# Two pairs of gain rows loaded through the weight ring instead of a buffer of their own

**Profiler page.** How to read it: one execution, slowest core, us unless ns; L and a number is a source line. 1 busy time by engine, 2 the same in 40 slices (tenths; PEclk the granted TensorE clock), 3 DMA queues, 4 the chain that set the end, 5 groups by cost and what they waited for, 6 DMA issues and landing times.

```text
span 1383.7 us, 19352 instructions
## 1 busy us (share of the span) xinstructions
PE 1322.7 (96%) x7972; PEld 1137.2 (82%) x7972; DVE 922.2 (67%) x1463; ACT 640.7 (46%) x975; POOL 69.3 (5%) x44
## 2 busy tenths in 40 slices
PE   7999999999999999999999998999998998899998
PEld 3687898988888888766888887989898987688886
DVE  5267766576655557554665557999999655665555
ACT  1432333455444445444644455444355535555553
POOL 0021000000200024000020001000000000000000
PEclk9999999999999999999999999999999999999999
DMA  8333100066565536231656554644543352355540
GB/s 299 133 111 120 32 1 1 31 213 228 190 208 191 187 123 223 98 106 61 213 186 209 192 192 135 199 152 154 183 139 125 115 197 96 114 196 197 192 169 31
DMA packets 151976, 205.49 MB, mean 149 GB/s; under 512 B 5552, under 2 KB 125488, under 8 KB 151760
## 3 DMA queue, kind: packets, MB, share of 16 engines
q1 hardware_dynamic: 151888, 204.25, 44.7%
HBM read 203.19 MB, written 1.05 MB: 148 GB/s over the span
## 4 chain that ended last, share of the span: by engine, by line
PE 76%; DVE 17%; ACT 4%; issue 2%; DMA 0%; DVEq 0%; SPq 0%; ACTq 0%
PE PS L554 14%; PE PS L508 12%; PE PS L509 11%; PE PS L510 11%; PE PS L555 7%; DVE PH L2470 4%; PE PS L854 4%; DVE WW L1909 4%; PE PS L749 2%; ACT WW L1335 1%; PE PS L891 1%; PE PS L910 1%; PE PS L917 1%; PE PS L693 1%; DVE PA L2174 1%
## 5 line engine op out<-in xcount | busy, mean ns | idle before, releaser
L1909 DVE TENSOR_TENSOR WW<-RG,WW 128x2048 fp32r<-128x2048 f32 x164 | 380.9, 2338 | 142.1 <-ACT WW L1335 141.6
L1335 ACT ACTIVATE WW<-RG 128x2048 fp32r<-128x2048 f32 x164 | 311.1, 1907 | 44.8 <-PE PS L510 41.4
L554 PE MATMUL PS<-AHL,WW 128*128 128x512 f32 x880 | 313.5, 400 | 2.3 <-DVE AHL L1948 1.8
L555 PE MATMUL PS<-AHL,WW 128*128 128x256 f32 x880 | 247.3, 281 | 0.0
L508 PE MATMUL PS<-AHL,WW 128*128 128x256 f32 x784 | 227.3, 290 | 10.6 <-DVE AHL L1954 6.9
L509 PE MATMUL PS<-AHL,WW 128*128 128x256 f32 x784 | 223.8, 285 | 0.0
L510 PE MATMUL PS<-AHL,WW 128*128 128x256 f32 x784 | 223.5, 285 | 0.0
L554 PEld LDWEIGHTS PS<-AHL,WW 128*128 128x128 f32 x880 | 166.0, 189 | 43.8 <-issue 2.0
L555 PEld LDWEIGHTS PS<-AHL,WW 128*128 128x128 f32 x880 | 166.8, 189 | 1.2
L508 PEld LDWEIGHTS PS<-AHL,WW 128*128 128x128 f32 x784 | 152.3, 194 | 14.6 <-issue 13.2
L509 PEld LDWEIGHTS PS<-AHL,WW 128*128 128x128 f32 x784 | 152.5, 195 | 0.5 <-issue 0.2
(11 more groups left out here) (324 smaller groups left out, 1816.4 us busy)
## 6 DMA issues: line engine op xcount, KB each, us to landing
RG<-in_ffn_w_in SPq DMA_DIRECT2D x44, 1024.0 KB, 5.2
RG<-in_w_ff SPq DMA_DIRECT2D x32, 1024.0 KB, 5.6
RG<-in_w_in SPq DMA_DIRECT2D x30, 1024.0 KB, 5.2
RG<-in_ffn_w_down SPq DMA_DIRECT2D x22, 1024.0 KB, 4.9
RG<-in_w_rkv SPq DMA_DIRECT2D x12, 1024.0 KB, 5.6
RG<-in_moba_w_qkv SPq DMA_DIRECT2D x12, 1024.0 KB, 7.9
RG<-in_w_o SPq DMA_DIRECT2D x4, 1024.0 KB, 7.8
RG<-in_wx_kv SPq DMA_DIRECT2D x4, 1024.0 KB, 5.4
```

The source lines that it names most:

```text
L554: e.matmul(PS[b][:, :].rearrange("p (a t) -> p a t", a=2), wh, AHL[:, :, k * 256:k * 256 + 256], start=k == 0, stop=False)
L555: return e.matmul(PS[b][:, 256:512], wl, AH[:, k * 256:k * 256 + 256], start=False, stop=k == 7)
L1335: s.activation(WH[hi_n % NW], ring(SPLIT[hi_n]), ACT.Copy, bias=0.0, scale=1.0).then_inc(s_hi, 1)
L1909: v.tensor_tensor(WL[lo_n % NW], ring(SPLIT[lo_n]), WH[lo_n % NW].bitcast(F32), ALU.subtract).then_inc(s_lo, 1)
```

**Timings so far.**

| what | value |
|---|---|
| time, median of 3 runs | 1385.15 us (1384.62 to 1385.54) |
| profiled execution | 1385.54 us, span 1383.7 us |
| TensorE busy (PE) | 1322.7 us, 96% of the span |
| VectorE busy (DVE) | 922.2 us, 67% |
| ScalarE busy (ACT) | 640.7 us, 46% |
| GpSimd busy (POOL) | 69.3 us, 5% |
| rounded copy of one piece, line 1335 | 1907 ns mean, x164 |
| remainder of one piece, line 1909 | 2338 ns mean, x164 |
| product of gate and up at 353.15 us, line 2056, GpSimd idle | 0.69 us |
| GpSimd's four operations of `h_out(0)` | start at 345.40, 358.72, 369.14, 379.17 us |
| GpSimd's four operations of `h_out(2)` | start at 693.48, 706.48, 716.90, 726.94 us |

**Task.**

```
for i in range(2):                     # 0: RWKV-7 time mix, 1: MoBA attention
    h = rwkv7_time_mix(x, ...) if i == 0 else moba_attention(x, ...)
    x = layer_norm(ALPHA * x + h, ln_mix_g[i], ln_mix_b[i])
    x = layer_norm(ALPHA * x + swiglu_ffn(x, ffn_w_in[i], ffn_w_down[i]), ln_ffn_g[i], ln_ffn_b[i])

def layer_norm(x, g, b):
    return (x - mean(x)) * rsqrt(var(x) + 1e-5) * g + b

def swiglu_ffn(x, w_in, w_down):       # 1024 -> 2 x 2816 -> 1024
    gate, up = split(x @ w_in, 2)
    return (silu(gate) * up) @ w_down
```

**Patch.** The gains and biases of layer norms 0 and 2 become ring pieces `ln0` and `ln2`, each in the list behind `u1` of its feed-forward (so ahead of `d0`). SyncE loads them with `gains()` into a ring buffer, where before it loaded them at the same place of its program into `GB`; `GB` and its semaphore go. The ring piece is released when GpSimd is done with it (`s_lh`). GpSimd's four operations wait for the splits of u0, g1, u1 and d0, where before they waited for d1, u3, d2 and u4 (counts `f0d1` + 1, 3, 5, 7).

```diff
--- before.py
+++ after.py
@@ -104,6 +104,8 @@
     for j in range(n + 1):
         if j < n:
             out += [f'f{f}{u}{j}' for u in units]
+            if j == 1 and f < 2:
+                out.append(f'ln{2 * f}')
         if j >= 1:
             out.append(f'f{f}d{j - 1}')
     return out
@@ -118,10 +120,10 @@
         + [f'ao{j}' for j in range(4)] + [f'co{j}' for j in range(4)] + [f'mx{j}' for j in range(4)]
         + ['xq0', 'xq1', 'xo0', 'xo1'] + ffn_names(2, 16, 'u') + ['nfin'])
 MEMW = ['mkA', 'mkB', 'mvA', 'mvB']
-RAW = EARLY + MEMW + ['ln1', 'ln3', 'kiwi', 'nfin']
+RAW = EARLY + MEMW + ['ln0', 'ln1', 'ln2', 'ln3', 'kiwi', 'nfin']
 SPLIT = [n for n in RING if n not in RAW]
 W = {n: i for i, n in enumerate(SPLIT)}
-PARTS = {'g2': 2, 'gn': 2, 'ln1': 2, 'ln3': 2, 'kiwi': 2}
+PARTS = {'g2': 2, 'gn': 2, 'ln0': 2, 'ln1': 2, 'ln2': 2, 'ln3': 2, 'kiwi': 2}
 SLOT, LANDED, BEFORE = {}, {}, {}
 _held, _sum = {}, [0] * 5
 for _i, _n in enumerate(RING):
@@ -173,7 +175,6 @@
             return ctx.enter_context(nc.semaphore(n))
 
         s_vo, s_ao, s_go = sem("dve_own"), sem("act_own"), sem("pool_own")
-        s_gb = sem("mix_gains_in")
         s_vec0, s_x1 = sem("mu_in"), sem("xT1_in")
         s_vec, s_x, s_mem, s_cst, s_p2, s_xres, s_out = (
             sem(n) for n in ("vec_in", "xT_in", "mem_in", "const_in", "w2a2_in", "x_in", "out_done"))
@@ -227,7 +228,7 @@
 
         FREED = {'lora': (s_lora, 2), 'g1': (s_lora, 4), 'v00': (s_vp, 2), 'v01': (s_vp, 4), 'v10': (s_vp, 6), 'v11': (s_vp, 8),
                  'mkA': (s_mkv, 2), 'mkB': (s_mkv, 4), 'mvA': (s_mkv, 6), 'mvB': (s_mkv, 8), 'g2': (s_gt, 4), 'gn': (s_gtg, 2), 'sel': (s_se, 10),
-                 'ln1': (s_lh, 2), 'ln3': (s_sq, 8), 'kiwi': (s_kim, 1)}
+                 'ln0': (s_lh, 1), 'ln1': (s_lh, 2), 'ln2': (s_lh, 3), 'ln3': (s_sq, 8), 'kiwi': (s_kim, 1)}
         for j in range(4):
             FREED[f'k{j}'], FREED[f'r{j}'] = (s_kr, 2 * j + 1), (s_kr, 2 * j + 2)
         for n_, w_ in W.items():
@@ -325,7 +326,6 @@
         GTf = v3(PF[:, 0:1024], 512)
         HTf = v3(PF[:, 1024:2048], 512)
 
-        GB = PH[:, 4096:6144]
         take = area(PH, 0)
         QQ = take(2048).rearrange("p (k t) -> p k t", k=8)
         KK = take(2048).rearrange("p (k t) -> p k t", k=8)
@@ -405,12 +405,7 @@
                         for u, un in enumerate(units):
                             piece(f'f{f}{un}{j}', wcols(w_in, u * 256 * n + 256 * j, 256))
                         if j == 1 and f < 2:
-                            if f == 0:
-                                d.wait_ge(s_yy, 8)
-                            else:
-                                d.wait_ge(s_pv, 16)
-                            for g_, h in ((a['lnmg'], 0), (a['lnmb'], 1)):
-                                d.dma_start(GB[:, 1024 * h:1024 * h + 1024], g_[f:f + 1, :].broadcast_to([128, 1024])).then_inc(s_gb, 16)
+                            gains(f'ln{2 * f}', a['lnmg'][f:f + 1, :], a['lnmb'][f:f + 1, :])
                     if j >= 1:
                         piece(f'f{f}d{j - 1}', wcols(w_down, 0, 1024, 2 * (j - 1), 2))
 
@@ -2662,18 +2657,15 @@
             g.memset(SS, 0.0).then_inc(s_zero, 1)
             def h_out(q):
 
-                gains = ring('ln1') if q == 1 else GB
-                if q == 1:
-                    g.wait_ge(*landed('ln1'))
-                else:
-                    g.wait_ge(s_gb, 16 * (q + 2))
+                gains = ring(f'ln{q}')
+                g.wait_ge(*landed(f'ln{q}'))
                 g.wait_ge(s_ly, 2 * q + 2)
                 g.wait_ge(s_lx, q + 1)
                 for tt in range(2):
-                    g.wait_ge(s_lo, W['mv1s'] + 1 + tt if q == 1 else W[f'f{q // 2}d1'] + 1 + 4 * tt)
+                    g.wait_ge(s_lo, W[('f0u0', 'mv1s', 'f1u0')[q]] + 1 + (tt if q == 1 else 2 * tt))
                     own_pool(g.tensor_tensor(H[:, tt, :], S1[:, tt, :], gains[:, 0:1024], ALU.mult))
                     if q != 1:
-                        g.wait_ge(s_lo, W[f'f{q // 2}d1'] + 3 + 4 * tt)
+                        g.wait_ge(s_lo, W[('f0u0', 'mv1s', 'f1u0')[q]] + 2 + 2 * tt)
                     own_pool.done()
                     t = g.tensor_tensor(H[:, tt, :], H[:, tt, :], gains[:, 1024:2048], ALU.add)
                 t.then_inc(s_lh, 1)
```

**Outcome.** The edit cost 0.78% of the run time.

The changed kernel takes 1396.65 us (median of 4 runs, 1394.43 to 1397.51) against 1385.2 us before: a ratio of 1.0078, 95% interval 1.0064 to 1.0090, so about 10.8 us longer by the ratio (the two medians lie 11.4 us apart). The profiled execution took 1396.71 us, its span is 1394.9 us against 1383.7 us.

What follows compares the result with a forecast made beforehand. TensorE, busy for 96% of the span, was taken to bound both gated feed-forwards; waits of 0.8 and 2.2 us plus a 0.6 us push made 3.6 us each, 7.2 us for both, so 1392.4 us, range 1388.0 to 1396.0.

Steps and rivals of the forecast that it cites:

- the sum: Both gated feed-forwards: waits of 3.0 us plus a push of 0.6 us make 3.6 us each, 7.2 us for both.
- The lookahead is one piece shorter, and d0 waits 0.8 us for it: At d0, split only at u1's call: its remainder follows the sums of g1, ready 335.45 against need 334.66, 0.8 us wait.
- GpSimd's first three operations push d0 by another 0.6 us: Before d0: these operations fall on the remainders and the product and may delay d0 by 0 to 1.7 us, taken as 0.6.
- GpSimd's fourth operation falls on the product ahead of g2, and g2 waits 2.2 us: At g2: product takes 2.14 us instead of 0.69, remainder ends at 343.2, d0 near 341.0, so some 2.2 us wait.
- The step from the end of d0's remainder to the start of the product: On the path for g2: the sum of u1 after d0's remainder, estimated at 0.75 us from the old order.
- No slack later gives it back, and loads land early enough: After the feed-forward waits: TensorE has no later slack to recover the 7.2 us, and loads add no wait.

**Why the prediction had the right mechanism for the waits and too small a sum.**

The prediction was 1392.4 us with a range to 1396.0; the kernel took 1396.65 us, some 10.8 us more than before (11.4 us between the medians) where 7.2 us were forecast.

The main cause of the loss is the count of places in the list. The gains became entries of the list that ScalarE and VectorE count when they split weights ahead; at g1 and u1 both thus reach one weight piece less, and TensorE waits for the remainders of d0 (2.15 and 1.79 us) and g2 (0.56 and 2.14 us) in the two gated feed-forwards. With the changed kernel's two calls reaching three places instead of two, everything else left alone, the time fell to 1386.23 us, a ratio of 1.0009 (0.9996 to 1.0021) to before. The size of the loss needs GpSimd's earlier operations as well: on the kernel before, the shorter lead alone gave 1389.89 us, GpSimd's earlier start alone 1386.5 us and both together 1394.56 us.

The step that failed is the sum: it had no term for TensorE's clock, and its term for what GpSimd does to d0 was too small. Step by step:

- The lookahead is one piece shorter, and d0 waits 0.8 us for it: right. With the shorter lead alone on the kernel before, d0 waited 0.79 us, and the kernel took 1389.89 us (ratio 1.0030).
- GpSimd's first three operations push d0 by another 0.6 us (0 to 1.7 allowed): too small. With the early operations added to the shorter lead, the wait for d0 went from 0.79 to 1.81 us; in the changed kernel it was 2.15 and 1.79 us, so the push is 1.0 to 1.4 us. Two delays follow each other on the path: a remainder takes 3.82 us beside GpSimd's second operation, and a product 2.33 us beside the third, so ScalarE comes to the sums of g1 late.
- GpSimd's fourth operation falls on the product ahead of g2, and g2 waits 2.2 us: right, except where half clock stood in between. g2 waited 2.14 us in the second feed-forward, and 2.16 and 2.20 us with both edits on the kernel before; the product took 2.30 us. (The step from the end of d0's remainder to the start of the product, put at 0.75 us, is 0.81 us by the rows that the forecast names; its sum comes out with 0.81.)
- TensorE's clock, which the sum left out: the term that was missing. Behind the new waits TensorE ran at half clock for two stretches (granted 0.51 in 335.1 to 338.5 us and 0.50 in 697.1 to 700.3 us), where before it had 1.00. The second cost about 1.6 us on top of the waits. The first cost as much of d0's time, but g2's wait shrank by about the same, from some 2.1 to 0.56 us.
- No slack later gives it back, and loads land early enough: right. The attention between the two feed-forwards took 96.77 us, against 96.79 before. SyncE now waits about 12 us in each feed-forward for GpSimd to release the gains' buffer, and TensorE waits for no load there.

So the sum for the two feed-forwards was 7.2 us by the forecast. With both edits on the kernel before, the new waits were 8.0 us, with one stretch of half clock (1.6 us) behind them; in the changed kernel they were 6.6 us with two such stretches (3.3 us): 9.9 us. The shortfall is the push of d0 (about 0.4 to 0.8 us for each feed-forward) and the clock. An estimate from these numbers is 1385.2 + 8.0 = 1393.2 us with the waits at full clock and 1385.2 + 9.9 = 1395.1 us with the changed kernel's two stretches of half clock. Of what is left to 1396.65 us, 0.7 us is a third stretch of half clock (0.50 in 642.6 to 645.7 us), ahead of the second feed-forward's new waits and not tied to them, and about 0.9 us isn't traced. In part it is chance, then, on which side of 1396.0 us the kernel came out: its five executions with a mean granted clock of 0.984 or 0.985 took 1394.43 to 1395.98 us, the seven with 0.981 to 0.983 took 1395.84 to 1397.51 us.

That the new waits bring the half clock is likely, but not shown. It followed waits of about 2 us in three of four feed-forwards (both of the changed kernel, the second one with both edits on the kernel before), and there was none at these places in the four traces whose waits there were under 0.8 us. But the first feed-forward with both edits waited 1.81 and 2.16 us and stayed at 1.00. And the third stretch, behind a wait of 1.95 us that every trace has, stands also in the traces with the reach put back, with GpSimd early alone and with both edits, but not in those of the kernel before and of the shorter lead alone. What decides stays open.

The two edits are not additive. The shorter lead alone brought 2.8 us of new waits, GpSimd's earlier start alone 0.7 us (ratio 1.0003, 0.9991 to 1.0014), both together 8.0 us. Before, d0's remainder was done at 331.38 us and needed at 334.66 us, 3.3 us early, in the timeline of DVE:

```profile
329.09 2.29 DVE L1909 TENSOR_TENSOR WW<-RG,WW 128x2048 fp32r<-128x2048 f32 x1 [1.11 <-ACT WW L1335]
```

Either delay fits into that lead or nearly so, the two together don't. And the shorter lead moves GpSimd's fourth operation, which waits for d0's split, onto the product ahead of g2: that product took 2.30 us in the changed kernel, and 0.69 us with the reach put back, where the same operation had ended 3.7 us ahead of it.

The overlap bears out the Trainium skill, "SBUF — State Buffer", section "Who interferes with whom": a VectorE instruction with two SBUF inputs contends with a GpSimd instruction that reads SBUF, and the port pair that the two engines share is an exclusive lock, so that the order of issue decides who blocks. The trace agrees: the product (two SBUF inputs) started 0.61 us into GpSimd's 2.37 us and ended at 337.72 us, just after GpSimd's end at 337.18 us, while the sum beside it, with one input in PSUM, kept its 0.75 us.

**What to carry to other kernels.**

When a lookahead is counted in places of a list, an entry that needs no work of the kind being looked ahead for shortens it; count work items, or raise the reach at the calls nearby, as the two calls did here (1396.65 to 1386.23 us). Sum delays against the lead of the path, not one by one: two that cost 2.8 and 0.7 us of waits alone cost 8.0 us together. Where a change makes a nearly always busy TensorE wait for some microseconds, leave room in the range for a stretch of half clock behind it (1.6 us here).

**What the runs showed that I had not expected.**

Waits of about 2 us were followed by half clock in three of four places: granted 0.50 from 697.1 to 700.3 us, for one, behind waits of 1.79 us at d0 and 2.14 us at g2. And a slower TensorE can hide a wait: with d0 at half clock in the first feed-forward, g2's remainder held TensorE for only 0.56 us instead of some 2.1 us.
